# Attention's values weighed once a head instead of once a query tile

### What does this kernel compute?

```python
def diff_attention(aq, ak, av, ...):
    q = apply_rope(...); k = apply_rope(...)          # two parts p of 64 a head
    v = av.reshape(B, T, ATT_HEADS, ATT_V_DIM).transpose(0, 2, 1, 3)
    def block(q_blk, k_blk, v_blk, q_start):          # one tile of 128 queries
        mask = jnp.arange(nk)[None, :] <= (q_start + jnp.arange(nq))[:, None]
        s = jnp.einsum('pbhqd,pbhkd->pbhqk', q_blk, k_blk)
        p = jax.nn.softmax(jnp.where(mask, s, neg), axis=-1)
        w = p[0] - lam * p[1]
        return jnp.einsum('bhqk,bhkv->bhqv', w, v_blk)
    ...
```

### Which lines change?

One weighing a head.

`weigh` runs once a head, when the turned weights of all four query tiles are there. ScalarE writes the turned weights into a buffer of the head in which the query tiles of one key block lie side by side (block kb at column 528 kb, its tiles kb to 3 behind one another). For each key block the four, three, two or one tiles that see it move past its values in one product, and the meta tokens' weights of all four tiles in one more. The buffers lie where `gate` will stand (heads 0 to 2) and where the keys stood (head 3); `wT` gives way to `metaT`. ScalarE waits for a weighing only ahead of the first tile of the next head.

```diff
+KEY_STEP = 400
...
-        wT = region("wT", TT + 1, P)
+        metaT = region("metaT", T)
+        weightsT = [over(f"weightsT{h}", place["gate" if h < HEADS - 1 else "kT"], TT * KEY_STEP + TT * P) for h in range(HEADS)]
...
+        def turned_keys(h, kb):
+
+            k0 = kb * (KEY_STEP + P)
+            return weightsT[h][:, k0:k0 + (TT - kb) * P]
+
+        def turned_queries(h, i):
+
+            return weightsT[h][:, i * P:i * P + (i + 1) * KEY_STEP].rearrange("p (k c) -> p k c", c=KEY_STEP)[:, :, 0:P]
...
-            def weigh(n):
-                h, i = divmod(n, TT)
-                pe.wait_ge(a_c, n + 1)
-                if i == 0 and h:
+            def weigh(h):
+                pe.wait_ge(a_c, TT * (h + 1))
+                if h:
                     pe.wait_ge(a_oc, h)
-                o = psA[:, 3, i * P:(i + 1) * P]
-                for kb in range(i + 1):
-                    pe.matmul(o, av[:, kb, h * P:(h + 1) * P], wT[:, kb, :], start=(kb == 0), stop=False)
-                pe.matmul(o, av[:, TT, h * P:(h + 1) * P], wT[:, TT, :], start=False, stop=True).then_inc(a_o, 1)
+                for kb in range(TT):
+                    pe.matmul(psA[:, 3, kb * P:T], av[:, kb, h * P:(h + 1) * P], turned_keys(h, kb), start=(kb == 0), stop=False)
+                pe.matmul(psA[:, 3, :], av[:, TT, h * P:(h + 1) * P], metaT, start=False, stop=True).then_inc(a_o, 1)
...
-                if n:
-                    weigh(n - 1)
+                if n and n % TT == 0:
+                    weigh(n // TT - 1)
...
-            weigh(HEADS * TT - 1)
+            weigh(HEADS - 1)
...
-                if n:
-                    act.wait_ge(a_o, n)
-                act.activation(wT[:, 0:i + 1, :], psB[:, 3, 0:(i + 1) * P].rearrange("p (a b) -> p a b", b=P), ACT.Copy)
-                act.activation(wT[:, TT, :], meta_turned(i), ACT.Copy).then_inc(a_c, 1)
+                if i == 0 and h:
+                    act.wait_ge(a_o, h)
+                act.activation(turned_queries(h, i), psB[:, 3, 0:(i + 1) * P].rearrange("p (a b) -> p a b", b=P), ACT.Copy)
+                act.activation(metaT[:, i * P:(i + 1) * P], meta_turned(i), ACT.Copy).then_inc(a_c, 1)
```

More of the change, by code:

```diff
@@ L1969, in level_exp, with take_attention @@
                 act.activation(lev[lv % 2], lev[lv % 2], ACT.Exp).then_inc(g_e, 1)
-            def take_attention(n):
-                act.wait_ge(a_o, n + 1)
-                act.activation(mixed[:, n // TT, :], psA[:, 3, :], ACT.Copy).then_inc(a_oc, 1)
+            def take_attention(h):
+                act.wait_ge(a_o, h + 1)
+                act.activation(mixed[:, h, :], psA[:, 3, :], ACT.Copy).then_inc(a_oc, 1)
             exps(0)
@@ L1999, in _ @@
                 if n == HEADS * TT - 1:
-                    take_attention(n)
+                    take_attention(h)
                 elif n and i == 0:
-                    take_attention(n - 1)
+                    take_attention(h - 1)
                 if n in FILLED:
```

### What did one profiled run look like?

How to read it: one execution, slowest core, us unless ns; L and a number is a source line. 1 busy time by engine, 2 the same in 40 slices (tenths; PEclk the granted TensorE clock), 3 DMA queues, 4 the chain that set the end, 5 groups by cost and what they waited for, 6 DMA issues and landing times.

```text
span 3091.4 us, 42447 instructions
## 1 busy us (share of the span) xinstructions
PE 3044.5 (98%) x15919; PEld 2600.3 (84%) x15919; DVE 2047.7 (66%) x3454; ACT 1169.7 (38%) x1674; POOL 747.7 (24%) x419
## 2 busy tenths in 40 slices
PE   8999999999999999999999999999999999999998
PEld 7688889999999988888888888888887867788887
DVE  6685549998899679888866665444444354446663
ACT  4354344354555433333333223333324344323322
POOL 2302434433333334444320002000003421240000
PEclk9999999999999999999999999999999999999999
DMA  5301336589999999999913323333322321123222
GB/s 163 91 28 42 102 134 204 170 274 350 344 356 356 351 386 391 390 376 386 367 60 95 95 89 102 95 97 99 96 95 92 102 72 35 48 96 95 95 89 96
DMA packets 182859, 541.28 MB, mean 175 GB/s; under 512 B 17728, under 2 KB 59968, under 8 KB 181824
## 3 DMA queue, kind: packets, MB, share of 16 engines
q1 hardware_dynamic: 127040, 376.58, 35.8%
q0 software_dynamic: 36864, 134.23, 11.5%
q10 hardware_dynamic: 18816, 28.62, 2.8%
HBM read 481.92 MB, written 52.69 MB: 173 GB/s over the span
## 4 chain that ended last, share of the span: by engine, by line
PE 87%; DVE 6%; DMA 3%; ACT 2%; issue 1%; SPq 0%; POOL 0%; ACTq 0%; DVEq 0%
PE ring_banks L309 24%; PE ring_banks L311 24%; PE ring_banks L310 24%; PE work_banks L309 2%; PE work_banks L310 2%; PE work_banks L311 2%; PE work_banks L1471 2%; PE ring_banks L1644 1%; PE work_banks L1615 1%; DMA v<-v 1%; DMA u_row<-u_rows,row_numbers 1%; DMA slot<-w 1%; DVE vlo L2973 1%; PE ring_banks L1308 1%; PE work_banks L1618 1%
## 5 line engine op out<-in xcount | busy, mean ns | idle before, releaser
L309 PE MATMUL ring_banks<-xx,wlo 128*128 128x512 f32 (+2 forms) x2704 | 1000.1, 370 | 3.9 <-DVE wlo L2349 1.6
L311 PE MATMUL ring_banks<-xx,whi 128*128 128x512 f32 (+2 forms) x2704 | 991.1, 367 | 0.0
L310 PE MATMUL ring_banks<-xx,whi 128*128 128x512 f32 (+2 forms) x2256 | 819.6, 363 | 0.0
L1755 ACT ACTIVATE whi<-slot 128x1024 fp32r<-128x1024 f32 x427 | 451.7, 1060 | 901.0 <-DMA slot<-w 575.5
L937 POOL TENSOR_TENSOR wlo<-slot,whi 128x1024 fp32r<-128x1024 f32 x155 | 381.5, 2469 | 1402.5 <-ACT whi L1755 1372.3
L309 PEld LDWEIGHTS ring_banks<-xx,wlo 128*128 128x128 f32 x2704 | 509.2, 188 | 68.5 <-DVE wlo L2349 1.8
L311 PEld LDWEIGHTS ring_banks<-xx,whi 128*128 128x128 f32 x2704 | 509.0, 188 | 63.6
L310 PEld LDWEIGHTS ring_banks<-xx,whi 128*128 128x128 f32 x2256 | 424.8, 188 | 47.1 <-issue 0.2
L2349 DVE TENSOR_TENSOR wlo<-slot,whi 128x1024 fp32r<-128x1024 f32 x272 | 331.9, 1223 | 176.7 <-ACT whi L1755 166.5
L2137 ACT ACTIVATE vhi<-v 128x1024 fp32r<-128x1024 f32 x128 | 135.6, 1062 | 312.2 <-DMA v<-v 310.7
L959 POOL DMA_INDIRECT v_row<-v,row_numbers x128 | 190.8, 1491 | 239.6 <-DVE row_sum L2924 196.9
(11 more groups left out here) (515 smaller groups left out, 4759.4 us busy)
## 6 DMA issues: line engine op xcount, KB each, us to landing
slot<-w SPq DMA_DIRECT2D x301, 512.0 KB, 3.6
slot<-u SPq DMA_DIRECT2D x128, 512.0 KB, 5.1
v<-v SPq DMA_DIRECT2D x128, 512.0 KB, 8.5
gates<-stage SPq DMA_DIRECT2D x47, 512.0 KB, 9.3
early<-early ACTq DMA_DIRECT2D x120, 192.0 KB, 5.2
gbuf<-gates SPq DMA_DIRECT2D x30, 768.0 KB, 9.3
ge<-early SPq DMA_DIRECT2D x30, 768.0 KB, 12.2
hT<-xT SPq DMA_DIRECT2D x8, 256.0 KB, 6.7
```

The costliest lines, as they stand in the source:

```text
L309: pe.matmul(out, w[1], x[0], start=start, stop=False)
L310: pe.matmul(out, w[0], x[1], start=False, stop=False)
L311: return pe.matmul(out, w[0], x[0], start=False, stop=stop)
L1755: act.activation(whi[s % RING], slot[s % RING], ACT.Copy).then_inc(whr, 1)
```

### What were the times without the change?

| | |
|---|---|
| median of 3 runs | 3090.19 us (3089.02 to 3092.47) |
| the profiled execution's own time | 3093.18 us |
| its span | 3091.4 us |
| TensorE (PE) busy | 3044.5 us, 98% |
| VectorE (DVE) busy | 2047.7 us, 66% |
| ScalarE (ACT) busy | 1169.7 us, 38% |
| GpSimd (POOL) busy | 747.7 us, 24% |
| PE's share of the chain that ended last | 87% |

### What happened to the run time?

The kernel needs nearly the same time, 0.18% more.

The kernel became slower: 3095.81 us, median of 17 runs (3092.22 to 3097.36), against 3089.95 us of the kernel before in the same series (17 runs, 3086.81 to 3092.47). The ratio is 1.0018 with a 95% interval of 1.0011 to 1.0025, so 3.4 to 7.7 us more. The range that had been given was 3083.5 to 3092.5 us.

A forecast was written before the change was run, and what follows sets the result against it. TensorE was taken to bound most of the stretch, with some weighing hidden behind VectorE. 3.9 us given back against 1.6 us of bunching left a net 2.3 to 2.7 of 3090: 3087.5 us, range 3083.5 to 3092.5.

The forecast's parts named there:

- the price of a wide product: In weighing, ten new f32 instructions a head, 512 columns at 0.24 us, need 1.8 us: 1.3 less a head, 5.3 in all.
- the time given back by the other steps: In attention, steps 1 to 3 give back 0.45, 0.67 and 0.89 us, 5 and 9 about 0.4 each, 13 and 14 1.1: 3.9.
- the bunching: Whole-head weighing takes 1.8 us against 1.1 for the last tile: 0.6 more after heads 0, 2 and at the end, 1.6 with jitter.
- The rival that was named: In weighing, wide f32 products over 128 rows run at half rate, 3.6 us a head: about 3096 us; no chance of its own.
- The floor that the prediction looked for: In weighing, narrow instructions cost 0.11 us each through a floor, which goes when fewer, wider ones move the same columns.

### Why was the prediction wrong?

**The main cause.** Weighing the values (multiplying them with the turned softmax weights) once a head gave TensorE next to no work back, and put the work of three more query tiles behind ScalarE's last copy of each head's weights, where TensorE is waited for. A head's weighing took 3.1 us in 28 narrow instructions before and 3.02 us in ten wide ones after. Behind a head's last tile there stood 1.1 us of it before and 3.0 us after. With only the weighing put back tile by tile, in the changed kernel's buffers, the kernel took 3090.07 us (0.9997 of the time before, 0.9989 to 1.0006). With the weighing once a head but in the old narrow products it took 3094.98 us (1.0016, 1.0007 to 1.0024). The change itself took 3095.81 us (1.0018, 1.0011 to 1.0025).

**The step that failed: the price of a wide product.** The prediction took 0.24 us for an f32 instruction of 512 columns, so 1.8 us a head and 1.3 us saved. It measured 0.43 us, so 3.0 us a head and 0.1 us saved. A 128-column f32 instruction at 0.11 us was not on a floor that width removes: four of them cost 0.44 us, the same as one of 512. The 0.24 came from the scores (the products of queries and keys), where four such instructions seemed to fit in about a microsecond. Those contract 64 rows, one part on the upper and one on the lower half, and the trace shows two of them under way 0.04 us after the start of the first. With the weighing cut to 64 rows, all on one half, an instruction of 512 columns still took 0.43 us. A warning stood in the trace of before: the scores' wide instructions are listed with 641 ns each there and the filler products of 512 columns, whose operands are rounded to fp32r, with about 400, though both seemed to add 0.23 to 0.24 us to the chain.

The Trainium skill, "FP8 and Floating Point Precision", section "TensorE Precision Notes", says: "True FP32: 4 passes through PE array". The trace agrees: an f32 product of 512 columns took 0.86 us in its two instructions, an fp32r one 0.23 us, so the first takes 3.7 times as long. The Trainium skill, "TensorEngine Tiling (Array Packing)", section "Key Properties", says that different tiles of the array can execute in parallel. The scores' two instructions that are under way at once agree with that.

**What was right: the time given back by the other steps.** The attention runs as 16 steps, one for each head and query tile, and the prediction expected 3.9 us from those of steps 1, 2, 3, 5, 9, 13 and 14, which no longer weigh. The traces show 0.88 and 0.66 us for the first two, and 0.45, 0.35, 0.43 and 0.66 for the last four. For step 1 0.45 us had been forecast; about 0.4 of its 0.88 belong to the clock, which in the profile of after stood at 1.2 GHz for 4.4 us of the start of the attention, and for 5.2 us before. Step 3 was expected to give 0.89 us; of that 0.62 us went into waiting for a weight slab, which TensorE now reached before it was ready.

**What was undersized: the bunching.** That is the work of a whole head gathered behind its last copy. The prediction put 1.6 us on it, 0.6 each after heads 0 and 2 and at the end. At the right price it is 1.9 us each (3.0 less 1.1), and the traces show 1.89 after head 2 and 1.91 at the end; head 0's share can't be read apart from step 3's. Head 1's was thought hidden behind VectorE, which prepares the operands of the recurrence's next products. At 1.8 us nearly all of it would have been: the weighing began at 190.3 us, and VectorE was done at 191.9. At 3.0 us the recurrence's products waited for it, and 1.34 us were lost. Together, with 1.9 for head 0, that is about 7 us against about 3.7 given back; the attention took 3.5 us longer (147.18 against 143.65 us).

**What wasn't foreseen: the clock behind it.** Tile by tile TensorE had the third tile's weighing to do while the last softmax ran; with the change it sat idle 1.4 us instead of 0.5 ahead of the last weighing. Some 17 us later, from 274.7 to 278.1 us, pairs of instructions took 0.43 us instead of 0.22, which is the lower clock of 1.2 GHz in place of 2.4. The stretch from the sums over the heads to the next such sums grew from 12.03 to 13.66 us, by 1.6 us. It did so in the two profiled kernels that weigh all rows of the last head at once, and not in the three that weigh it tile by tile. That the weighing at the end brings this dip about is not shown beyond that: each kernel has one profiled execution, and such dips come and go elsewhere too. From 2482.7 to 2485.9 us the granted clock is 0.50 in the kernel before and 1.00 in the four others. Why it comes 17 us later isn't settled either. 3.5 and 1.6 make 5.1 us, inside the 3.4 to 7.7 us of the interval, as 3.5 alone is.

**The rival that was named.** The prediction's strongest way to slower was that wide f32 products over 128 rows run at half the scores' rate, with four bunches of 2.5 us against 3.9 returned and about 3096 us. In its mechanism that is what happened, though not because of the 128 rows: 64 took as long. That its time was met is in part luck, since the bunches cost about 7 us and not 10, and the clock's 1.6 us, which it didn't have, made up for half of that. It had no chance of its own. Its 3096 us lie within 0.2% of the time before, as the measured time does, and the range ended at 3092.5 us, below that case's own time. A rival whose price is one unmeasured rate should have widened the range to where it ends.

### What carries over to other kernels?

Before products are merged to be wider, find what a narrow one pays for: if its time goes in proportion to its columns, merging saves nothing, whatever the number of instructions. Take the price from instructions of the same type on the same rows of the array, and look whether instructions that seem cheap run side by side with others. Work that is spread over steps fills gaps and hides behind other engines; gathered at the end of a group it stands behind the last input, and what was hidden or paid in small parts is then paid at once.

### What did the hardware show beside that?

Contracting only 64 of 128 rows in the weighing, with the same columns and the same order, took 3108.46 us in the one run there is, against 3095.81 for the change. Where the change had a granted clock of 1.00, this kernel shows less. Windows of the kernel with half the rows:

```profile
165.00:200.00 35.00, 34.28 (x196) 27.42 (x195) 25.43 (x38) 13.24 (x23) 0.00 (x0) 0.85 0.00 1
200.00:220.00 20.00, 18.74 (x114) 14.48 (x114) 17.89 (x25) 8.76 (x18) 0.00 (x0) 0.88 0.00 1
220.00:252.00 32.00, 31.41 (x168) 22.24 (x167) 21.86 (x37) 14.42 (x31) 0.00 (x0) 0.91 0.23 82
```

The change shows 1.00 in all three, with TensorE no busier (33.27, 17.74 and 31.41 us). The lower values come from two stretches, 174.3 to 184.6 and 215.3 to 225.5 us, in which the granted clock is 0.50, the level of 1.2 GHz. Around them it is 1.00, and no product of the weighing lies in either. That the halved rows brought them about is not shown. Executions of a kernel with all rows differ as well: with the weighing once a head in narrow products, 12 runs took 3090.07 to 3102.21 us, with a mean granted clock of 0.998 down to 0.992. The run with half the rows had 0.991.

A second thing is that a product of 64 columns is no cheaper than one of 128: the recurrence's 32 f32 instructions of 64 columns take 3.52 us, 0.11 each, as the 128-column ones do. The floor that the prediction looked for exists, but no higher than at 128 columns. Each of these instructions has its own load of 128 x 128 weights, and no run tells whether the 0.11 us is the product's floor or the load's.
